# A decoder layer on eight cores: products with the values three blocks behind the scores, and the last sum of squares of an mLSTM head among the next head's scores

## What was changed

`LAG` = 3 takes the place of 2 in the three attention generators: in turn i the product is that of block i-3, and a group takes its blocks and 3 more turns, 15 and 19, so 34 in a head. The closing turn of a group (f32 matmul, reciprocal, division) is one turn later. The turn strings follow. In `SCORE_TURNS` the last two runs of `tt` become `ttt`, and its first `m` and first `tp` move out: a head after the first now begins its scores with `tpmm`, in which the two `m` are turn 13 of the head before (the sum of squares and the norm) and turn 1 of its own. `CHUNK_TURNS` ends with one `m` in place of two. The first head begins with `tpm`. The last head's ten `m` are as before.

```diff
@@ -1091,15 +1091,16 @@
 
 
         START_TURNS = "ppppp t ppppp t ppppp t ppppp tt ppppp tt ppppp t"
-        SCORE_TURNS = "m tp tp t m tp tp tp tt  tp tp t m tp tp tp tt  tp tp t tp tp tp tt  tp tp t tp tp tp tt"
-        CHUNK_TURNS = "mtpp mtppp mtpp mtppp mtpp mtppp mtpp mtppp m m"
+        SCORE_TURNS = " tp t m tp tp tp tt  tp tp t m tp tp tp tt  tp tp t tp tp tp ttt tp tp t tp tp tp ttt"
+        CHUNK_TURNS = "mtpp mtppp mtpp mtppp mtpp mtppp mtpp mtppp m"
         LAST_TURNS = "mmmmmmmmmm"
 
         def in_turns(mlstm, attention, projections):
-            turns = START_TURNS + (SCORE_TURNS + CHUNK_TURNS) * (H - 1) + SCORE_TURNS + LAST_TURNS
-            for who in turns.replace(" ", ""):
+            turns = "tpm" + SCORE_TURNS + (CHUNK_TURNS + "tpmm" + SCORE_TURNS) * (H - 1) + LAST_TURNS
+            for who in (START_TURNS + turns).replace(" ", ""):
                 next({"m": mlstm, "t": attention, "p": projections}[who])
 
+        LAG = 3
         m_banks, t_banks = [0, 1, 2, 3], [4, 5, 6, 7]
 
         def bank_of(pe, banks, keep=False):
@@ -1531,7 +1532,7 @@
                     kbs = KBS[tg]
                     nb = None
                     pend = []
-                    for i in range(len(kbs) + 2):
+                    for i in range(len(kbs) + LAG):
                         if i < len(kbs):
                             kb = kbs[i]
                             jd = max(0, kb - 8 - 4 * tg)
@@ -1547,7 +1548,7 @@
                             pe_bank["s", hh, tg, i] = b
                             pend.append((i, kb, jd, n % 4))
                             n += 1
-                        if i >= 2:
+                        if i >= LAG:
                             i_, kb_, jd_, slot = pend.pop(0)
                             if i_ == 0:
                                 nb = bank_of(pe, t_banks, True)
@@ -1557,7 +1558,7 @@
                                 pe.wait_ge(*W("a_at", "p", hh, tg, i_))
                             cs = slice(jd_ * 128, 512)
                             pe.matmul(bank(nb)[:, cs], Vh[:, kb_, :], pT[slot][:, cs], start=(i_ == 0), stop=(i_ == len(kbs) - 1)).then_inc(*I("pe_at", "o", hh, tg, i_))
-                        if i == len(kbs) + 1:
+                        if i == len(kbs) + LAG - 1:
                             give_back(t_banks, nb, ("v_at", "oa", hh, tg))
                             db = bank_of(pe, t_banks)
                             pe.wait_ge(*W("v_at", "sum", hh, tg, len(kbs) - 1))
@@ -1625,7 +1626,7 @@
                         a.wait_ge(*W("a_at", "rk", hh))
                     yield
                 for tg in range(2):
-                    for i in range(len(KBS[tg]) + 2):
+                    for i in range(len(KBS[tg]) + LAG):
                         if i < len(KBS[tg]):
                             kb = KBS[tg][i]
                             cs = slice(max(0, kb - 8 - 4 * tg) * 128, 512)
@@ -1636,7 +1637,7 @@
                                 a.wait_ge(*W("v_at", "sum", h4, t4, i4))
                             a.activation(pT[n % 4][:, cs], bank(pe_bank["s", hh, tg, i])[:, cs], AF.Exp, scale=rk[:, kb:kb + 1]).then_inc(*I("a_at", "p", hh, tg, i))
                             n += 1
-                        if i == len(KBS[tg]) + 1:
+                        if i == len(KBS[tg]) + LAG - 1:
                             nb, db = pe_bank["nd", hh, tg]
                             a.wait_ge(*W("pe_at", "d", hh, tg))
                             if hh or tg:
```

## The program it belongs to

```
out_a = mla_attention(...)          # 8 heads, softmax over causal scores
qk    = silu(causal_conv(ml_qk))    # queries and keys of the mLSTM
hm    = mlstm_chunkwise(q, k, v, i, f)       # 8 heads, chunk by chunk with a carried state
hm    = rmsnorm(hm, mlstm_norm_g) * sigmoid(ml_o)
mixed = sigmoid(g_a) * (out_a @ w_proj_a) + sigmoid(g_b) * (hm @ w_proj_b)
x = x + gate * (mixed @ w_out)
x = x + gate * hier_moe(...)        # 32 experts, 2 per token
```

## Baseline

| | |
|---|---|
| median of 3 runs | 3115.74 us (3113.8 to 3118.84) |
| the profiled execution's own time | 3102.44 us |
| its span, slowest core (core 2) | 3100.9 us (all cores: 3071.7 to 3100.9) |
| TensorE (PE) busy | 2383.8 us, 77% |
| VectorE (DVE) busy | 1121.6 us, 36% |
| ScalarE (ACT) busy | 1031.7 us, 33% |
| GpSimd (POOL) busy | 515.3 us, 17% |
| mean granted TensorE clock, core 2 | 0.898 of 2.4 GHz |
| chain that ended last | PE 39%, DMA 38%, ACT 8%, issue 7%, DVE 6% |

### Profiler output for the unedited kernel

The page is one execution under the profiler, slowest core; times in us unless marked ns, Lnnn a source line. Parts: engine busy times, 40 slices in busy tenths (PEclk is TensorE's granted clock), DMA queues, the critical chain, the costliest instruction groups (busy, mean ns, idle before and its releaser), DMA issues.

```text
span 3100.9 us, 42328 instructions; the slowest of 8 cores (3071.7 to 3100.9 us)
## 1 busy us (share of the span) xinstructions
PE 2383.8 (77%) x14900; PEld 1382.8 (45%) x15064; DVE 1121.6 (36%) x1978; ACT 1031.7 (33%) x1807; POOL 515.3 (17%) x631
## 2 busy tenths in 40 slices
PE   3498846877777777759999992786789998986875
PEld 1244422333333333324444441565566676764654
DVE  2633435245556555551111265121223232221221
ACT  2321123355656666551111131332233333332221
POOL 1001000011011100010000002221414244232311
PEclk8699977989899989879999995898899999998988
DMA  9899977987779877567998458799898988999996
GB/s 199 163 172 174 169 144 150 111 117 105 107 110 125 105 107 108 87 97 121 149 149 129 111 177 211 174 191 216 185 218 201 238 197 201 228 176 172 162 171 130
DMA packets 85340, 485.05 MB, mean 156 GB/s; under 512 B 38992, under 2 KB 39888, under 8 KB 58128
## 3 DMA queue, kind: packets, MB, share of 16 engines
q0 software_dynamic: 73760, 428.64, 79.9%
q1 hardware_dynamic: 11376, 53.69, 5.7%
HBM read 890.15 MB, written 168.08 MB: 341 GB/s over the span
## 4 chain that ended last, share of the span: by engine, by line
PE 39%; DMA 38%; ACT 8%; issue 7%; DVE 6%; POOL 1%; DVEq 0%; ACTq 0%; POOLq 0%; another core or an unknown queue 0%; SPq 0%
DMA D_out<-big 25%; PE ps L494 16%; PE ps L1260 5%; DMA big<-D_w_up_e 5%; PE ps L1857 4%; PE ps L2239 3%; DMA big<-D_w_ada 2%; DMA big<-D_w_pab 2%; PE ps L286 2%; DMA big<-D_x_own 2%; PE ps L1559 1%; DMA big<-D_w_head 1%; PE ps L1545 1%; ACT big L2270 1%; PE ps L1544 1%
## 5 line engine op out<-in xcount | busy, mean ns | idle before, releaser
L2239 PE MATMUL ps<-big 128*128 128x256 bf16 x4992 | 587.6, 282 | 125.7 <-DVE big L2305 65.2
L494 PE MATMUL ps<-big 128*128 128x512 bf16 (+3 forms) x2807 | 624.4, 379 | 38.4 <-DMA big<-D_w_pab 17.5
L2239 PEld LDWEIGHTS ps<-big 128*128 128x128 bf16 x4992 | 502.4, 101 | 215.4 <-issue 136.6
L2270 ACT ACTIVATE big<-ps,big 128x256 bf16<-128x256 bf16 x624 | 288.4, 599 | 448.2 <-PE ps L2219 448.2
L494 PEld LDWEIGHTS ps<-big 128*128 128x128 bf16 (+2 forms) x2880 | 271.9, 99 | 370.7 <-issue 75.3
L2305 DVE SCALAR_TENSOR_TENSOR big<-ps,big 128x512 f32<-128x512 f32 x312 | 220.4, 747 | 341.8 <-DMA D_out<-big 264.0
L2253 PE MATMUL ps<-big 128*128 128x512 bf16 x1209 | 274.6, 381 | 13.5 <-ACT big L2270 8.4
L1260 PE MATMUL ps<-big 128*128 128x512 bf16 x1007 | 266.8, 399 | 5.9 <-DVE big L1087 5.0
L2298 DVE TENSOR_TENSOR big<-ps,big 128x512 bf16<-128x512 f32 x78 | 54.0, 692 | 554.6 <-PE ps L2239 551.5
L2176 POOL DMA_INDIRECT D_out<-big x78 | 124.7, 1598 | 684.0 <-DVE big L2305 462.2
L2253 PEld LDWEIGHTS ps<-big 128*128 128x128 bf16 x1248 | 119.1, 98 | 158.7 <-issue 29.6
(11 more groups left out here) (325 smaller groups left out, 2605.3 us busy)
## 6 DMA issues: line engine op xcount, KB each, us to landing
big<-D_w_ada POOLq DMA_DIRECT2D x24, 2048.0 KB, 36.9
big<-D_w_down_e POOLq DMA_DIRECT2D x21, 2048.0 KB, 45.8
big<-D_w_gate_e POOLq DMA_DIRECT2D x20, 2048.0 KB, 47.2
big<-D_w_up_e POOLq DMA_DIRECT2D x20, 2048.0 KB, 39.7
D_bf_up<-D_w_up_e POOLq DMA_DIRECT2D x12, 2048.0 KB, 51.0
D_bf_gate<-D_w_gate_e POOLq DMA_DIRECT2D x12, 2048.0 KB, 66.5
big<-D_bf_up POOLq DMA_DIRECT2D x12, 2048.0 KB, 29.8
big<-D_bf_gate POOLq DMA_DIRECT2D x12, 2048.0 KB, 44.9
```

What stands on the lines that cost most here:

```text
L494: i = pe.matmul(bank(b)[0:m, 0:n], w[:, kc, m0:m0 + m], rhs[:, kc, t0:t0 + n], start=(kc == 0), stop=(kc == nk - 1))
L2239: i = pe.matmul(bank(b)[:, h * CAP:(h + 1) * CAP], w[:, kc, fc * 128:(fc + 1) * 128], xgT[s % 2][:, kc, :], start=(kc == 0), stop=(kc == K ...
L2270: i = a.activation(xgT[s % 2][:, kc, :], pb[:, c * CAP:(c + 1) * CAP], AF.Identity, bias=sh_m[:, kc:kc + 1], scale=gsc_m[:, kc:kc + 1])
```

## Measured

The kernel now needs 1.1% less time.

The changed kernel takes 3086.73 us (median of six runs, 3117.29 us before on the same chip); the ratio is 0.9892, 95% interval [0.9876, 0.9908], so 1.1% faster, some 31 to 34 us.

What follows compares the result with a forecast made beforehand. Chains between engines, no full engine, were taken as the bound. About 5 us for each of heads 1 to 6, 4.5 for head 0, 4 for head 7 gave 38 us, counted as 34: 3082 us, range 3070 to 3092.

Steps and rivals of the forecast that it cites:

- The sum of squares: Head's start: a score and four projection matmuls shrink the 5.2 us wait to 3.9; gain 0.4 us.
- The new wait at K: Transposes of K in the first group: TensorE waits some 2 us for the key's product; cost taken as nothing.
- My upper bound: Behind the wait at the transposes of K: 2.5 us lost per head if TensorE then runs at half rate.
- the chain: ScalarE and VectorE work at the head's start: VectorE's second sum and the convolution start 0.4 us sooner.
- the clock eats half: Rival, 20%: half rate may come twice, behind both holes; 2.5 us gained per head, 18 in all, 3098.
- First group: Products three blocks behind in the first scores' group: its closing sum comes 1.0 us sooner, 869.31 to 868.35.
- The border: Between the two groups, the largest term: 5.0 us sooner, of which 1.0 from the first group, 4.0 its own.
- The end of the second group: Last score to last product: one more product behind the score starts exponential and mask up to 0.2 us sooner.
- Behind the heads: Projections after the heads: no DMA backlog, so that stage moves as a whole and the gain lasts.
- The clock of the second group: TensorE's granted clock in the second group of scores: to rise from 0.87 to above 0.9.
- The lag does nothing: Rival, 8%: VectorE's chain sets both groups; only 3 to 8 us from the heads' start remain, 3110.
- half rate throughout the first group: Rival, 8%: slower; half rate from transposes of K to closing sum loses 24 us in all, 3140.

Runs made afterwards that it cites:

- e5: Changed kernel with 11 matmuls of no use in TensorE's wait at the transposes of K: median 3068.61 us, ratio to before 0.9856.
- e2: Kernel before with products three blocks behind, the sum of squares left in its old place: median 3074.35 us, ratio to before 0.9873.
- e3: Kernel before with the second output-gate projection's eviction ahead of the first group's closing turn, products two behind: ratio to before 0.9967.
- e4: Changed kernel with the second output-gate projection's eviction put back behind the first group's closing turn: median 3083.12 us, ratio to before 0.9897.
- e7: Changed kernel with K transposes and query's convolution one attention and one projection turn later: median 3071.54 us, ratio to before 0.9870.

## Afterwards

### Why the prediction came out as it did

The time (3082 forecast, 3087 measured) lies in the forecast's own range, and the gain of 31 is near the 34 taken. That is partly luck, as it isn't the sum of the terms as I had them: one term has the wrong sign, and one that I didn't have is worth 8 us; without it the time would have been 3095 us, outside the forecast's own range of 3070 to 3092.

- *The sum of squares.* The wait for the square was forecast at 3.9 us, measured 3.60; that the first exponential costs ScalarE nothing holds (827.22 lies in the gap before 828.20). The new wait at K was forecast at 2 us and is 3.14: K is ready when I said, but TensorE is done with the work ahead of it 3.9 us behind the sum of squares and not 5.0 (843.09 to 848.1), as full rate is back at 830.76. And there the step failed: I took nothing for its price, because a wait of 1.7 us at 858.13 had no half rate behind it. This one had. My upper bound was 2.5 us per head; e5 measures 8.9 us in seven heads, 1.3 each. With the clock up A is 0.3 to 0.4 us shorter than without the move, as I gave to the chain (31.1 us a head in e5, 31.4 in e2), but B gives that back. The first rival, "the clock eats half", had the mechanism; it struck in A alone. And the trace of before already held the warning: in the heads of core 0 at 757 and 1228 us, the product of 858.13 waits 1.97 us, and half rate follows:

```profile
757.07 0.38 PE L1559 MATMUL ps<-big 128*128 128x512 bf16 x1 [1.97 <-ACT big L1637]
...
759.06 1.91 PE L1260 MATMUL ps<-big 128*128 128x512 bf16 x4
```

- *First group.* Forecast 1.0 us sooner; A is 0.2 us per head longer (227.1 against 225.9). The lag brings 0.7 us of the 1.0 (e2: 220.7), of which most is the two heads just shown, in which A took 33.5 us before (31.8 in the other five); the half rate takes it away.
- *The border.* Forecast 4.0 us per head behind the closing sum; B is 3.2 us shorter on average, 1.0 in the last head. I split it into 2.2 us of waits and 1.8 of half rate. The waits are gone; the half rate is the part that I had too large. By the clocks of the earlier trace rows and after, both 0.87, the 25.9 us of the second group held 6.7 us at half rate and the 22.6 us still hold 5.9. In heads 0 to 6 B was 23.3 to 26.5 us, and is 20.9 to 21.7 after. What I had as one cause is two that cover each other (e3, e4): the eviction's place gives 17.6 us with products two behind, and 1.6 with three.
- *The end of the second group.* Up to 0.2 us: the wait at the next to last masked product went from 0.38 to 0.17 us, the last stays 0.61.
- *Chunks.* Not in the sum, measured 8.4 us, and the cause stays open. I counted on no change there. Without it the kernel would have ended 13 us above the forecast in place of 5.
- *Behind the heads.* The medians agree with stages that moved as a whole, as the idle DMA of the earlier trace rows let expect; TensorE's waits for the first projection's weights are 19.8 us after and were 17.5. The forecast of 3068 us for a profile missed: it took the same microseconds off an execution that had been 13 us faster than its median, and the new trace came out at 3089.67.
- The clock of the second group was to rise above 0.9; it is 0.87 still.
- *Rivals.* "The lag does nothing" falls by e2, "half rate throughout the first group" by 840.88, where full rate is back after 6 us. Two of their sums were off, with nothing hanging on it: 2.5 us in eight heads are 20 and not 18, and work that takes 16.8 us at full rate would lose up to 16.8 us at half, not 8.4. The rule in the Trainium skill, "TensorE: Matmul & The Clock Gate", "A second HAM failure mode: psum-queue depth-cycling", that idle times between groups of matmuls make the clock swing and cost throughput, agrees with the first group of the changed kernel (0.81 against 0.90 with the lag alone) and not with the chunks, which keep their waits and run at 1.00.

### What to carry to other kernels

Where TensorE waits in a fixed order of turns, try the consumer one turn further behind its producer before you move other work: where the buffers allow it, as the four p tiles and three score banks did here, it lets queued work run ahead of the wait. When you move work into a hole, find the next wait of that engine and work out how long it becomes; the hole may only have moved, and the clock behind it may fall. One harmless wait in one head is no proof: look at every head of the trace. Of two edits in one change, time each: here one was worth more than both.

### What the runs showed that I had not expected

A TensorE wait of 3.14 us had half rate for the 6 us behind it (834.49), waits of 1.4 us (e7) and 1.9 us (e2) in the same place had not, and matmuls of no use in it brought the full rate back. Between these the length alone doesn't tell: the first head of the changed kernel waits 2.56 us for K on every core, with half rate behind it on four cores and full rate on the other four. And the same chunk instructions took 36.3 or 38.0 us, by a half-rate stretch that came in most heads of the kernel before and in none with the lag (of the seven heads with a successor); why is open.
